# A hybrid decoder step on one core: the convolution norm's tiles added by VectorE first, two unread products taken out of the pause ahead of the experts, and convolution steps dealt out 2, 3, 4 per unit

## The chip, the cores and the metric

The kernel runs on one core of a Trainium2 chip. The metric is the device time of one execution in microseconds (us); lower is better. TensorE (PE in the profile), VectorE (DVE), ScalarE (ACT), GpSimd (POOL) and SyncE (SP) run programs of their own and meet only at semaphores.

## The reference, cut to what matters

One layer on 280 tokens of 1024 features (16 meta tokens, 256 prompt tokens, 8 samples), all in float32. The parts that the change touches:

```
u = glu_a * sigmoid(glu_b);  c = causal_conv(u, 31 taps per channel) + conv_b
mu = mean(c);  var = mean((c - mu)**2)                       # over the 1024 channels
y_a = silu((c - mu) * rsqrt(var + EPS) * ln_g + ln_b) @ w_conv_out
y_b = (groupnorm(retention(q, k, v)) * silu(g_ret)) @ w_ret_out
x += (sigmoid(gate_a) * y_a + sigmoid(gate_b) * y_b) @ w_o
x += mixture_of_experts(rmsnorm(x))                          # 16 experts, 2 per token
```

## The kernel before

Features lie on the 128 partitions, in 8 tiles of 128 (`KT`), tokens along the free dimension; 264 of the 280 tokens (`OUT`, all but the meta tokens) go through the norms.

**The mixer** is a list of 112 units (`UNITS`), each 128 output columns of a weight: 24 products of [128x128] by [128x264] (8 tiles, times high by high, high by low and low by high parts). glu is 0 to 15, q 16 to 23, k 24 to 31, v 32 to 47, gret 48 to 63, ret 64 to 79, gate_b 80 to 87, gate_a 88 to 95, cout 96 to 103, wo 104 to 111. All engines run through the same loop `for w in range(NMIX)`. ScalarE's body w begins with `hi(w + 2)` (line 755, rounds the weight of a unit two ahead into `w_hi`; it waits until TensorE is through unit w - 1, since there are three slots), VectorE's with `lo(w + 2)` (line 1086, the remainder into `w_lo`), and TensorE's unit w waits for `lo(w)`. Then come what the unit needs itself (for gate_b: a sigmoid into `sg` on ScalarE at line 864, and `yb * sg` on VectorE at line 1183) and, on VectorE, `conv_steps(conv_quota(w))` at line 1122: the convolution, 31 taps by 8 tiles = 248 steps of 128x256, is dealt out over the units by `QUOTA`, of which the first entry that is not above w counts.

**The convolution's norm** is laid between the gate units. After unit 85's steps VectorE adds the samples' columns (line 1284, eight small instructions). In unit 86 (`LN_MEAN`) TensorE multiplies the eight tiles of `conv` by a matrix of 1/1024 (`mean_d`) into one bank (line 1755), VectorE subtracts that mean (line 1290), and ScalarE squares into `ln_sq` (line 954). In unit 88 (`LN_VAR`) TensorE does the same with `ln_sq` (line 1761), ScalarE takes the root (line 957), VectorE the reciprocal (1293) and the product (1296). In unit 90 (`LN_SIG`) ScalarE applies Silu to the eight tiles (line 964). A float32 product stands as two rows in the profile, so eight of them are 16 rows.

**Ahead of the experts** lies a serial stretch: router, ranks, `find` (which rows each expert takes, line 1788), `weigh` (1798), `last_places` (1808), `to_features(0)` (expert 0's rows turned to features, line 1827), `x_parts` (their high part by ScalarE at 998, their low part by VectorE at 1423), and the first products of expert 0 (line 1837). Expert 0's rows come by an indirect DMA that GpSimd issues (line 706) once the list of rows is there. In its pauses TensorE computes products that nobody reads: `turn_over(n)`, n float32 products of 128x512 into a spare bank (line 1585, two rows each). `lo_chunk(2)` on VectorE (line 1091) makes the low part of the third block of expert weights; SyncE loads block 7 into the same buffer when it is done.

Of the kernel before, what the change touches and what calls it, by code (L numbers as in the profile page):

```python
# [6 lines left out]
KT = D // 128  # L7
# [7 lines left out]
CW = 31  # L15
# [9 lines left out]
OUT = slice(NMETA, T)  # L25
# [140 lines left out]
SLOTS = 5  # L166
STEPS = 22
LN_MEAN, LN_VAR, LN_SIG, LN_OUT = (FIRST["cout"] - n for n in (10, 8, 6, 5))
QUOTA = [(LN_MEAN, 0), (FIRST["ret"], 4), (STEP0 + 15, 1), (STEP0, 4), (FIRST["v"], 4), (FIRST["q"], 2), (4, 3), (0, 0)]
ON_AT = [max(STEP0 + 15 + f // 2, GRET + 1 + f) for f in range(ET)]  # L170


# [149 lines left out]
def build(nc, A, W, L, H2, YD, C, C2, O):  # L322
# [4 lines left out]
    with ctx:  # L327
# [3 lines left out]
        def sem(name):  # L331
            return ctx.enter_context(nc.semaphore(name))
# [113 lines left out]
        def cst(name):  # L446
            at, k = CON[name]
            return con[:, at:at + k]
# [43 lines left out]
        xg_in = [sem(f"xg_in{i}") for i in range(2)]  # L492
        y_out = [sem(f"y_out{i}") for i in range(2)]
        yy_in = [sem(f"yy_in{i}") for i in range(3)]
        gf_in = sem("gf_in")
        zeroed, vw_ready, q_ready, yhi_last, ylo_last, fin_ready, sum_done = (sem(n) for n in (
            "zeroed", "vw_ready", "q_ready", "yhi_last", "ylo_last", "fin_ready", "sum_done"))
        fin_t, fin_y, fin_ssq, fin_std, fin_h = (sem(n) for n in ("fin_t", "fin_y", "fin_ssq", "fin_std", "fin_h"))
# [17 lines left out]
        def evacuated(e, name):  # L516

            _, f, k = TILE[name]
            if f == "F":
                e.wait_ge(fin_y, 3)  # L520
            else:
                e.wait_ge({"A": act_freed, "D": dve_freed, "L": ylo_last}[f], k)
# [546 lines left out]
        def _(dve):  # L1069
# [24 lines left out]
            def by_token(half):  # L1094

                for tt, (t0, nt) in enumerate(MT):
                    dve.wait_ge(ssq_ready, 3 * half + tt + 1)
                    free(dve.tensor_copy(xk[0:nt, tt, half * 512:(half + 1) * 512], bank(("xk", half, tt))[0:nt, :]))

            convs = []  # L1100
            for p in range(4):
                for t in range(CW):
# [44 lines left out]
            for w in range(NMIX):  # L1147
# [133 lines left out]
                if w == LN_MEAN - 1:  # L1281
                    conv_steps(len(convs))
                    for f in range(KT):
                        last = dve.scalar_tensor_tensor(out=conv[:, f, TP:T], in0=u[:, f, PAD + TP:UW], scalar=cw[:, f, CW - 1:CW],
                                                        in1=csamp[:, f, :], op0=ALU.mult, op1=ALU.add)
                    last.then_inc(conv_step, 1)
                if w == LN_MEAN:
                    seen(dve, ("lm",))
                    mb = bank(("lm",))[:, OUT].rearrange("p (a t) -> p a t", a=1).broadcast_to([128, KT, N])
                    free(dve.tensor_tensor(conv[:, :, OUT], conv[:, :, OUT], mb, ALU.subtract))  # L1290
                if w == LN_VAR:
                    evacuated(dve, ("lv",))
                    link(dve.reciprocal(rstd[:, OUT], rstd[:, OUT]))
                    rb = rstd[:, OUT].rearrange("p (a t) -> p a t", a=1).broadcast_to([128, KT, N])
                    dve.wait_ge(csq_ready, 1)
                    dve.tensor_tensor(conv[:, :, OUT], conv[:, :, OUT], rb, ALU.mult).then_inc(cz_ready, 1)
                    dve.wait_ge(cz_ready, 1)
                if LN_OUT < w <= LN_OUT + 4:
# [114 lines left out]
            for i in range(2):  # L1413
                seen(dve, ("pt", i))
                free(dve.tensor_copy(pt[:, i, :], bank(("pt", i))[:, 0:N]))
            lo_chunk(2)

            def x_parts(e, rd):

# [6 lines left out]
            def experts_dve(rd):  # L1426
                n_e = rd * NE
                at = {"k": 0}

                def ahead():  # L1430

                    if at["k"] + LOOK < NCE:
                        lo_chunk(rd * NCE + at["k"] + LOOK)
                    at["k"] += 1

                if rd:
                    places(rd)
                    slot_weights(rd)
                for i in range(0 if rd else LOOK, LOOK):
                    lo_chunk(rd * NCE + i)  # L1440
                x_parts(0, rd)
                for e in range(NE + 1):
                    g = n_e + e
                    if e < NE:
                        for _ in range(2):
                            ahead()
                    if e == NE and rd == 0:
                        y_low(LAST[0], 0)
                        row_sum(0, 2, 0)
                    if e > 0:  # L1450
                        dve.wait_ge(aThi_ready, g)
                        free(dve.tensor_tensor(aT_lo[:, :, :], bank(("tr", e - 1, rd))[:, :].rearrange("p (k c) -> p k c", k=4),
                                               aT_hi[:, :, :].bitcast(f32), ALU.subtract))
                    if e + 1 < NE:
                        x_parts(e + 1, rd)
                    if e < NE:
                        for _ in range(2):
                            ahead()
                        seen(dve, ("hu", e, rd))
                        if g >= 2:  # L1460
                            seen(dve, ("tr", (e - 2) % NE, rd if e >= 2 else rd - 1))
                        evacuated(dve, ("hg", e, rd))
                        free(dve.tensor_tensor(t_f[:, e % 2, :], bank(("hu", e, rd))[:, :], sgm[:, e % 2, :], ALU.mult))
                    if e > 0:
                        for _ in range(2):
                            ahead()
# [69 lines left out]
        def _(pe):  # L1536
# [11 lines left out]
            def done(ins):  # L1548
                ins.then_inc(tile_ready, 1)
# [71 lines left out]
            for w in range(NMIX):  # L1621
# [127 lines left out]
                            ins = pe.transpose(b[0:PAD + NSAMP, f * 128:(f + 1) * 128], u[:, 4 * q + f, TP:UW], ident)  # L1749
                        done(ins)  # L1750
                if w == LN_MEAN:
                    pe.wait_ge(conv_step, KT * CW + 1)
                    b = opened(("lm",))
                    for f in range(KT):
                        ins = pe.matmul(b[:, OUT], cst("mean_d"), conv[:, f, OUT], start=f == 0, stop=f == KT - 1)  # L1755
                    done(ins)
                if w == LN_VAR:
                    pe.wait_ge(csq_ready, 1)
                    b = opened(("lv",))
                    for f in range(KT):  # L1760
                        ins = pe.matmul(b[:, OUT], cst("mean_d"), ln_sq[:, f, OUT], start=f == 0, stop=f == KT - 1)
                    done(ins)

            evacuated(pe, ("m", NMIX - 2))
            to_tokens(1)
# [75 lines left out]
            def experts_pe(rd):  # L1841
                find(rd)
                if not rd:
                    turn_over(2)
                weigh(rd)
                if not rd:
                    last_places()
                    turn_over(2)
                to_features(0, rd)
                if not rd:  # L1850
                    turn_over(1)
                for e in range(NE + 1):
                    if e < NE:
                        evacuated(pe, ("xp", e, 1, rd))
                        b = opened(("hg", e, rd))
                        for i in range(2):
                            ins = stream(b[:, :], ("g", e, i), rd, x_hi[:, e % 2, 4 * i:4 * i + 4], x_lo[:, e % 2, 4 * i:4 * i + 4],
                                         i == 0, i == 1)
                            if i == 0:
                                ins.then_inc(half_used, 1)  # L1860
                        done(ins)
                    if e > 0:

                        evacuated(pe, ("hu", e - 1, rd))
                        b = opened(("tr", e - 1, rd))
                        for k in range(4):
                            ins = pe.transpose(b[:, k * 128:(k + 1) * 128], t_f[:, (e - 1) % 2, k * 128:(k + 1) * 128], ident)  # L1867
                        done(ins)
                    if e + 1 < NE:
                        to_features(e + 1, rd)  # L1870
                    if e < NE:
                        b = opened(("hu", e, rd))
                        for i in range(2):
                            ins = stream(b[:, :], ("u", e, i), rd, x_hi[:, e % 2, 4 * i:4 * i + 4], x_lo[:, e % 2, 4 * i:4 * i + 4],
                                         i == 0, i == 1)
                            if i == 0:
                                ins.then_inc(half_used, 1)
                        done(ins)
                    if e == NE and rd == 0:
                        evacuated(pe, ("dn", LAST[0], 0, 0))  # L1880
                        for tt in (2, 0, 1):
                            opened(("fin", tt, 0))
                            done(last_part(0, tt, 0))
                    if e > 0:
                        evacuated(pe, ("tr", e - 1, rd))
                        for j in range(2):
                            b = opened(("dn", e - 1, j, rd))
                            done(stream(b[:, :], ("d", e - 1, j), rd, aT_hi, aT_lo, True, True))
# [61 lines left out]
```

## Time and profile before

| | |
|---|---|
| three runs | 814.58, 817.04, 817.72 us; median 817.04 |
| the profiled execution's own time | 814.54 us |
| its span in the profile | 812.6 us |
| TensorE busy | 96% of the span |
| VectorE, ScalarE, GpSimd busy | 81%, 63%, 12% |
| mean granted TensorE clock | 0.986 of full speed |

The span runs from the first instruction to the last on the core; the time has some 2 us around it. Busy TensorE is counted from the issue of a product to its modelled end, so 96% says that it seldom stood still, not that it did useful work all the time: the unread products count too. The granted clock has two levels, 1.2 and 2.4 GHz, shown as 0.5 and 1.0.

### The profile page before, as it was taken

The page shows a single profiled execution, that of the slowest core. Times are in us where ns is not written, and L with a number is a line of the kernel's source. Part 1 is how long each engine was busy: PE and PEld are TensorE (multiplying, and loading weights), DVE is VectorE, ACT ScalarE, POOL GpSimd, SP SyncE. Part 2 cuts the span into 40 slices and gives each one's busy share as a digit, 9 for nine tenths or more (in the row PEclk, how much of TensorE's full clock was granted, in tenths as well). Part 3 has the DMA queues.
Part 4 walks back from the last instruction along what each step waited for, and adds up shares of the span by engine and source line. Part 5 has one row for each costly group of instructions (what it writes and reads, how often), then busy time and mean ns, then how long its engine had stood idle before and what let it go on. Part 6 is the DMA issues. An engine that isn't in the chain of part 4 may idle for free.

```text
span 812.6 us, 12152 instructions
## 1 busy us (share of the span) xinstructions
PE 780.3 (96%) x4781; PEld 665.1 (82%) x4781; DVE 660.8 (81%) x885; ACT 508.2 (63%) x632; POOL 96.9 (12%) x120
## 2 busy tenths in 40 slices
PE   8989999999999999999889897999999999999994
PEld 4989999767676699999789894788888888888873
DVE  5698999767687878899567567789899889989987
ACT  7324446566667675435384362688888888888873
POOL 0100000233243200000002001011111121110000
PEclk9999999999999999999999998999999999999998
DMA  9944454688888736455248544699999999999972
GB/s 336 384 159 169 161 192 157 241 322 314 273 291 268 298 128 215 156 178 186 104 136 317 209 169 161 222 343 377 381 378 367 362 368 356 378 375 353 356 276 83
DMA packets 39173, 213.27 MB, mean 262 GB/s; under 512 B 7381, under 2 KB 7637, under 8 KB 19244
## 3 DMA queue, kind: packets, MB, share of 16 engines
q1 hardware_dynamic: 23268, 165.39, 55.0%
q0 software_dynamic: 15408, 45.71, 16.2%
q10 hardware_dynamic: 432, 1.31, 0.4%
q8 instruction: 40, 0.66, 0.3%
q14 instruction: 25, 0.20, 0.1%
HBM read 193.45 MB, written 31.65 MB: 277 GB/s over the span
## 4 chain that ended last, share of the span: by engine, by line
PE 87%; DVE 8%; ACT 2%; issue 1%; DMA 1%; DVEq 0%; ACTq 0%
PE bank L1559 36%; PE bank L1837 32%; PE bank L1671 3%; PE bank L1706 2%; PE bank L1617 2%; DVE w_lo L1086 2%; DVE conv L1122 2%; PE bank L1827 2%; PE bank L1721 1%; PE bank L1735 1%; PE bank L1742 1%; PE bank L1682 1%; PE bank L1585 1%; PE bank L1867 1%; PE bank L1755 1%
## 5 line engine op out<-in xcount | busy, mean ns | idle before, releaser
L1559 PE MATMUL bank<-h_hi,w_hi 128*128 128x264 f32 (+1 forms) x640 | 189.2, 296 | 5.1 <-DVE w_lo L1086 5.0
L1559 PE MATMUL bank<-h_lo,w_hi 128*128 128x264 f32 (+1 forms) x640 | 184.5, 288 | 0.0
L1559 PE MATMUL bank<-h_hi,w_lo 128*128 128x264 f32 (+1 forms) x640 | 184.4, 288 | 0.0
L1091 DVE TENSOR_TENSOR ring_lo<-raw,ring_hi 128x2048 fp32r<-128x2048 f32 x72 | 163.6, 2289 | 25.3 <-ACT ring_hi L762 25.3
L1086 DVE TENSOR_TENSOR w_lo<-raw,w_hi 128x1024 fp32r<-128x1024 f32 x112 | 136.8, 1223 | 42.3 <-ACT w_hi L755 42.0
L755 ACT ACTIVATE w_hi<-raw 128x1024 fp32r<-128x1024 f32 x112 | 117.9, 1052 | 74.2 <-PE bank L1559 73.8
L762 ACT ACTIVATE ring_hi<-raw 128x2048 fp32r<-128x2048 f32 x72 | 138.2, 1920 | 19.3 <-PE bank L1837 19.3
L1559 PEld LDWEIGHTS bank<-h_hi,w_hi 128*128 128x128 f32 x640 | 120.9, 189 | 10.3 <-DVE w_lo L1086 7.1
L1559 PEld LDWEIGHTS bank<-h_lo,w_hi 128*128 128x128 f32 x640 | 120.9, 189 | 0.6 <-issue 0.2
L1559 PEld LDWEIGHTS bank<-h_hi,w_lo 128*128 128x128 f32 x640 | 120.8, 189 | 0.0
L1122 DVE SCALAR_TENSOR_TENSOR conv<-u,vec,conv 128x256 f32<-128x256 f32 x240 | 101.8, 480 | 0.2
L1837 PE MATMUL bank<-ring_hi,x_hi 128*128 128x512 f32 x192 | 75.7, 394 | 0.7 <-DVE x_lo L1423 0.7
L1837 PE MATMUL bank<-ring_lo,x_hi 128*128 128x512 f32 x192 | 75.0, 391 | 0.0
L1837 PE MATMUL bank<-ring_hi,x_lo 128*128 128x512 f32 x192 | 74.9, 390 | 0.0
L1091 DVE TENSOR_TENSOR w_lo<-raw,w_hi 128x2048 fp32r<-128x2048 f32 x24 | 55.0, 2290 | 6.1 <-ACT w_hi L762 6.1
L1260 DVE SCALAR_TENSOR_TENSOR S_ring<-bank,kT,S_ring 128x512 f32<-128x512 f32 x52 | 36.0, 745 | 24.2 <-PE bank L1721 20.2
L762 ACT ACTIVATE w_hi<-raw 128x2048 fp32r<-128x2048 f32 x24 | 46.1, 1920 | 6.4 <-PE bank L1837 4.4
L1837 PEld LDWEIGHTS bank<-ring_hi,x_hi 128*128 128x128 f32 x192 | 36.1, 188 | 9.0 <-DVE x_lo L1423 1.5
L1837 PEld LDWEIGHTS bank<-ring_lo,x_hi 128*128 128x128 f32 x192 | 36.0, 188 | 7.9
L1837 PEld LDWEIGHTS bank<-ring_hi,x_lo 128*128 128x128 f32 x192 | 36.1, 188 | 7.5
L712 POOL DMA_INDIRECT y_rows<-Y,idx x14 | 21.3, 1520 | 161.1 <-ACT Y L1048 161.1
L1837 PE MATMUL bank<-ring_hi,aT_hi 128*128 128x512 f32 x96 | 37.5, 391 | 0.0
(280 smaller groups left out, 1488.9 us busy)
## 6 DMA issues: line engine op xcount, KB each, us to landing
raw<-weights SPq DMA_DIRECT2D x152, 1024.0 KB, 7.2
S_ring<-in_state_ret POOLq DMA_DIRECT2D x26, 512.0 KB, 6.7
out_ret_sample<-S_ring POOLq DMA_DIRECT2D x26, 512.0 KB, 6.4
S_five<-in_state_ret POOLq DMA_DIRECT2D x6, 512.0 KB, 4.7
out_ret_sample<-S_five POOLq DMA_DIRECT2D x6, 512.0 KB, 7.3
out_ret_prompt<-S_out POOLq DMA_DIRECT2D x8, 256.0 KB, 4.8
y_rows<-xg POOLq DMA_DIRECT2D x4, 512.0 KB, 6.8
raw<-y_rows SPq DMA_DIRECT2D x2, 1024.0 KB, 6.1
```

The costliest lines, as they stand in the source:

```text
L712: pool.indirect_dma_start(YD, bass.IndirectOffsetOnAxis(ap=idx[:, NE + e:NE + e + 1], axis=0), Y[:, e % 2, :], None, bounds_check=2 * N - ...
L755: act.activation(part_view(w_hi, w), raw_view(w), ACT.Copy).then_inc(hi_ready, 1)
L762: act.activation(ring_view(ring_hi, k), raw[raw_slot(c)][:, :].rearrange("p (k n) -> p k n", k=4), ACT.Copy).then_inc(chunk_hi, 1)
L1086: dve.tensor_tensor(part_view(w_lo, w), raw_view(w), part_view(w_hi, w).bitcast(f32), ALU.subtract).then_inc(lo_ready, 1)
L1091: dve.tensor_tensor(ring_view(ring_lo, k), raw[raw_slot(NCM + k)][:, :].rearrange("p (k n) -> p k n", k=4), ring_view(ring_hi, k).bitcast( ...
L1122: dve.scalar_tensor_tensor(out=out, in0=src, scalar=w_t, in1=out, op0=ALU.mult, op1=ALU.add).then_inc(conv_step, 1)
L1260: ins = dve.scalar_tensor_tensor(out=st, in0=bank(("vb", k, j))[:, :], scalar=kT[:, f, TP + smp:TP + smp + 1], in1=st, op0=ALU.mult, op1=A ...
L1559: ins = pe.matmul(out, a[:, k, cols], b[:, k0 + k, :], start=first and k == 0 and j == 0, stop=last and k == ks - 1 and j == 2)
L1617: ins = pe.matmul(o_samp[q:q + NSAMP, :], qm[:, 2 * h + dt, smp, :], state(2 * s + j)[:, dt, :], start=s % 4 == 0, stop=s % 4 == 3)
L1671: ins = pe.matmul(b[:, :], k_tok[0:nt, tt, dt * 128:(dt + 1) * 128], v_tok[h][0:nt, tt, :], start=tt == 0, stop=tt == 2)
L1706: ins = pe.matmul(b[:, f0:TP], v_tok[h][0:nt, tt, e0:e0 + 128], P[0:nt, col + f0 - t0:col + TP - t0], start=tt == 0, stop=tt == 2)
L1837: ins = pe.matmul(out, a[:, kk, :], b[:, kk, :], start=first and kk == 0 and j == 0, stop=last and kk == 3 and j == 2)
```

## The change

Three edits.

1. `QUOTA`: 2 convolution steps instead of 1 in units 52 to 63, 3 instead of 4 in units 64 to 79, still 4 in units 80 to 85; whatever is left is done in unit 85, as before.
2. The norm: a new VectorE function `halved` adds the eight tiles pairwise (4 + 4, 2 + 2, 1 + 1 tiles, three instructions, each waiting for the one before) into `ln_sq[:, 0]`. It is called after the last convolution step for the mean, and at the start of `LN_VAR` in unit 88 for the variance. TensorE then does one product with `mean_d` instead of eight, both times, and waits for a new semaphore `csum_ready`.
3. Ahead of the experts: `turn_over(2)` between `last_places()` and `to_features(0)` is taken out, and VectorE does `lo_chunk(2)` after `x_parts(0)` instead of before it.

```
-QUOTA = [(LN_MEAN, 0), (FIRST["ret"], 4), (STEP0 + 15, 1), (STEP0, 4), (FIRST["v"], 4), (FIRST["q"], 2), (4, 3), (0, 0)]
+QUOTA = [(LN_MEAN, 0), (FIRST["gate_b"], 4), (FIRST["ret"], 3), (STEP0 + 15, 2), (STEP0, 4), (FIRST["v"], 4), (FIRST["q"], 2), (4, 3), (0, 0)]
...
+            def halved(src):
+
+                n = KT
+                while n > 1:
+                    n //= 2
+                    ins = dve.tensor_tensor(ln_sq[:, 0:n, OUT], src[:, 0:n, OUT], src[:, n:2 * n, OUT], ALU.add)
+                    src = ln_sq
+                    if n > 1:
+                        link(ins)
+                ins.then_inc(csum_ready, 1)
...
                     last.then_inc(conv_step, 1)
+                    all_stored(dve)
+                    dve.wait_ge(conv_step, KT * CW + 1)
+                    halved(conv)
...
                 if w == LN_VAR:
+                    dve.wait_ge(csq_ready, 1)
+                    halved(ln_sq)
                     evacuated(dve, ("lv",))
                     link(dve.reciprocal(rstd[:, OUT], rstd[:, OUT]))
                     rb = rstd[:, OUT].rearrange("p (a t) -> p a t", a=1).broadcast_to([128, KT, N])
-                    dve.wait_ge(csq_ready, 1)
...
-            lo_chunk(2)
...
                 x_parts(0, rd)
+                if rd == 0:
+                    lo_chunk(2)
...
                 if w == LN_MEAN:
-                    pe.wait_ge(conv_step, KT * CW + 1)
+                    pe.wait_ge(csum_ready, 1)
                     b = opened(("lm",))
-                    for f in range(KT):
-                        ins = pe.matmul(b[:, OUT], cst("mean_d"), conv[:, f, OUT], start=f == 0, stop=f == KT - 1)
-                    done(ins)
+                    done(pe.matmul(b[:, OUT], cst("mean_d"), ln_sq[:, 0, OUT], start=True, stop=True))
                 if w == LN_VAR:
-                    pe.wait_ge(csq_ready, 1)
+                    pe.wait_ge(csum_ready, 2)
                     b = opened(("lv",))
-                    for f in range(KT):
-                        ins = pe.matmul(b[:, OUT], cst("mean_d"), ln_sq[:, f, OUT], start=f == 0, stop=f == KT - 1)
-                    done(ins)
+                    done(pe.matmul(b[:, OUT], cst("mean_d"), ln_sq[:, 0, OUT], start=True, stop=True))
...
                     last_places()
-                    turn_over(2)
                 to_features(0, rd)
```

## Rows read from the trace of the kernel before

**Rows 1.** The page: busy time, share of the span and instructions of each engine.
```profile
PE 780.3 (96%) x4781; PEld 665.1 (82%) x4781; DVE 660.8 (81%) x885; ACT 508.2 (63%) x632; POOL 96.9 (12%) x120
```

**Rows 2.** Busy time by stretch around the norm: from:to, us, engines, granted clock, DMA.
```profile
386.90:389.80 2.90, 0.03 (x1) 0.00 (x0) 2.90 (x14) 0.48 (x1) 0.00 (x0) 1.00 0.62 209
389.80:395.00 5.20, 5.17 (x17) 4.09 (x17) 1.46 (x2) 0.00 (x0) 0.00 (x0) 0.67 0.20 85
401.00:404.40 3.40, 3.40 (x19) 2.91 (x17) 2.43 (x3) 2.66 (x4) 0.00 (x0) 1.00 0.36 106
```

**Rows 3.** The chain that ended last, around the norm: start us, us, what.
```profile
388.68 1.11 DVE conv L1284 x8
389.83 5.52 PE bank L1755 x16
...
404.75 5.85 PE bank L1559 x48
...
418.78 6.10 PE bank L1559 x48
```

**Rows 4.** VectorE in order of time around the norm: start us, us, instruction, idle before.
```profile
387.01 1.67 DVE L1122 SCALAR_TENSOR_TENSOR conv<-u,vec,conv 128x256 f32<-128x256 f32 x4
...
389.69 1.22 DVE L1086 TENSOR_TENSOR w_lo<-raw,w_hi 128x1024 fp32r<-128x1024 f32 x1
390.83 0.43 DVE L1183 TENSOR_TENSOR yb<-yb,sg 128x264 f32<-128x264 f32 x1
395.39 2.35 DVE L1290 TENSOR_TENSOR conv<-conv,bank 128x2112 f32<-128x2112 f32 x1 [4.13 <-PE bank L1755]
400.73 1.23 DVE L1086 TENSOR_TENSOR w_lo<-raw,w_hi 128x1024 fp32r<-128x1024 f32 x1 [2.98 <-ACT w_hi L755]
...
402.21 1.22 DVE L1086 TENSOR_TENSOR w_lo<-raw,w_hi 128x1024 fp32r<-128x1024 f32 x1
```

**Rows 5.** ScalarE in order of time: the square and the root.
```profile
397.78 1.97 ACT L954 ACTIVATE ln_sq<-conv 128x2112 f32<-128x2112 f32 x1 [10.27 <-DVE conv L1290]
...
404.79 0.48 ACT L957 ACTIVATE rstd<-bank,con 128x264 f32<-128x264 f32 x1 [1.11 <-PE bank L1761]
```

**Rows 6.** TensorE in order of time: the first product of unit 91.
```profile
410.82 0.39 PE L1559 MATMUL bank<-h_hi,w_hi 128*128 128x264 f32 x1 [0.23 <-DVE w_lo L1086]
```

**Rows 7.** VectorE in order of time: a two-operand instruction over four tiles of 264.
```profile
281.03 1.26 DVE L1278 TENSOR_TENSOR oT<-oT,rstd 128x1056 f32<-128x1056 f32 x1
```

**Rows 8.** VectorE at the end of gret, units 62 and 63.
```profile
317.27 0.48 DVE L1122 SCALAR_TENSOR_TENSOR conv<-u,vec,conv 128x256 f32<-128x256 f32 x1
317.80 1.23 DVE L1086 TENSOR_TENSOR w_lo<-raw,w_hi 128x1024 fp32r<-128x1024 f32 x1
318.94 0.43 DVE L1152 TENSOR_TENSOR on_lo<-oT,on_hi 128x264 fp32r<-128x264 f32 x1
```

**Rows 9.** TensorE in order of time: the first product of unit 64.
```profile
319.47 0.36 PE L1559 MATMUL bank<-on_hi,w_hi 128*128 128x264 f32 x1 [0.24 <-issue]
```

**Rows 10.** The chain ahead of the experts.
```profile
506.37 3.36 PE bank L1585 x4
509.73 0.70 PE bank L1827 x4
```

**Rows 11.** Busy time by stretch ahead of the experts.
```profile
500.40:503.30 2.90, 2.90 (x5) 1.35 (x5) 2.53 (x13) 0.00 (x0) 1.35 (x2) 0.50 0.00 0
503.30:506.30 3.00, 3.00 (x20) 2.28 (x18) 0.97 (x3) 0.00 (x0) 1.27 (x1) 1.00 0.37 82
506.30:509.50 3.20, 3.20 (x5) 1.19 (x5) 2.65 (x3) 0.00 (x0) 0.00 (x0) 0.56 0.08 29
```

**Rows 12.** All engines in order of time: the read of expert 0's rows, and the moved instruction.
```profile
501.64 1.08 POOL L706 DMA_INDIRECT xg<-h_rows,idx  x1 [65.75 <-DVE idx L1384]
...
506.76 2.28 DVE L1091 TENSOR_TENSOR w_lo<-raw,w_hi 128x2048 fp32r<-128x2048 f32 x1
```

**Rows 13.** DMA issued from 501.6 to 502.0 us: what, queue, count, us from issue to landing.
```profile
xg<-h_rows,idx POOLq DMA_INDIRECT x1, 4.1
```

More of the change, by code:

```diff
@@ L494, in build @@
         yy_in = [sem(f"yy_in{i}") for i in range(3)]
-        gf_in = sem("gf_in")
+        gf_in, csum_ready = sem("gf_in"), sem("csum_ready")
         zeroed, vw_ready, q_ready, yhi_last, ylo_last, fin_ready, sum_done = (sem(n) for n in (
```

## The prediction

> **What bounds the kernel now.** I read the page first: TensorE is busy in 96% of the span, VectorE in 81% [rows 1]. So a change pays only where TensorE stands still, or where it does work that nobody needs. I then looked at the three places that the diff touches, each in the table by stretch (is TensorE busy, and at which clock), in the chain that ended last (who sets the time there), and in the order of time of each engine (what is queued behind what).
>
> Around the norm TensorE stands still from 386.9 to 389.8 us, while VectorE is busy in all 2.90 us of it; the next 5.2 us run at a mean clock of 0.67 [rows 2]. The chain there is VectorE, then the 16 rows of the mean (5.52 us), units 87 and 88, the 16 rows of the variance, and units 89 and 90 (5.85) [rows 3]. The reader should see two things. The same 16 rows fill a stretch of 5.20 us at the mean and one of 3.40 at the variance (I call unit 89's start 404.4), and the difference of 1.8 us is the clock: it fell to its lower level after the pause of 2.9 us, and did not fall at the second place, where the stretch has 1.00 [rows 2]. And at the second place TensorE went without a pause from unit 88 into the variance. So eight products there are a price, but VectorE is not late; it becomes the question whether it will be.
>
> Ahead of the experts the chain runs through the unread products [rows 10]: there, the pause is filled beyond its end.
>
> **The quotas.** Of the names and numbers in `QUOTA`: unit 52 stands at step 148 of 248 (36 by unit 15, 32 by 31, 80 by 51). Before, 12 + 64 + 24 steps follow and it is exactly full. After, 24 + 48 + 24 = 96: four steps are left over, and unit 85 does eight instead of four. One step costs 0.397 us (387.01 to 388.60 for four) [rows 4].
> - gret, units 52 to 63: one step more. VectorE has idle stretches there; TensorE is hit at one place, unit 64's first product, which waits for the low part of the fourteenth retention tile: it ended at 319.37 and the product started at 319.47 [rows 8, 9]. A second step after 317.27 ends at 318.07 instead of 317.67, and the low weight that started at 317.80 (its high part was only just there) starts at 318.07: +0.27, taken as **+0.3**. Bounds: 0 and 0.4 (a whole step).
> - ret, units 64 to 79: TensorE has no pause in it; a step less frees nothing. Cover: the units themselves. It only brings VectorE into unit 80 earlier by one step, 0.40, since two idle stretches per pair of units keep it level otherwise.
> - The convolution's end: 0.40 earlier, 4 x 0.397 = 1.59 later, so 1.19 later: the samples' columns end at 390.97 instead of 389.78 [rows 3].
>
> **The norm.** VectorE's additions are 1056, 528 and 264 elements per partition. The rows have 1.26 us for 1056 [rows 7] and 0.43 for 264 [rows 4, 8]; 528 lies between, 0.70 by the straight line. With 0.02 for each wait that is 2.45 us. Mean: ready at 393.43. One product (two rows) and unit 87 starts at about 394.0, instead of 395.0. That looks like a gain of 1.0, but TensorE is not what comes next. VectorE's body 86 still has the low weight and yb * sg (1.14 us from 389.69 to 390.83, and 0.34, by which the second's 0.43 takes the engine until the next one starts: 1.48) ahead of the subtraction, which therefore starts at 394.93 instead of 395.39: 0.46 earlier. Behind it hang, one after the other, the square (397.78), the high weight of unit 89, its low weight (400.73), yb * sg, and the low weight of unit 90, which starts at 402.21 and ends at 403.43 [rows 4, 5]. All that moves 0.46 earlier, to 402.97. Only then comes the second addition, since it stands behind both low weights in VectorE's program: 402.97 + 2.45 = 405.42. TensorE is through unit 88 by 400 to 402, so it **now waits there for 3.5 to 5.5 us**, where before it did not wait at all; and behind that wait stand all later units. Unit 89 starts at 405.8 to 406.2 (one product at the higher or the lower clock), not at 404.4.
>
> From there two chains race to unit 91. The one of VectorE: before, the root started at 404.79, 0.4 behind unit 89 [rows 5], and unit 91 at 410.82, released by its low weight after an idle of 0.23 [rows 6]. After, the root starts at 406.2 or (low clock) 406.6; reciprocal, product and low weight are as they were: unit 91 at 412.2 to 412.6, +1.4 to +1.8. The one of TensorE: 405.8 + 5.85 = 411.7 at the higher clock, and up to 1.8 more if the clock falls after this pause, 413.5, +2.7. I take **+2.0**, the middle between 1.4 and 2.7: the clock fell after a pause of 2.9 us in this trace, and this one is longer, but part of the low stretch may be over when units 89 and 90 run. From unit 90's end on (sigmoid, eight Silu, high and low weight, unit 93 at 418.78 [rows 3]) nothing is touched. Bounds: if the second addition hid entirely, seven products of 0.42 us go (3.40 / 8), with 1.0 at the mean: -3.9. If other executions have no low clock at the mean, before is 1.8 better there and the loss is up to +4.6.
>
> **Ahead of the experts.** The two unread products (four rows) take 3.36 us, at a mean clock of 0.56 [rows 10, 11]. Expert 0's rows were read at 501.64 and landed 4.1 us later, at 505.74 [rows 12, 13]; TensorE would be there at 506.37, so nothing waits for the DMA, and the transposes, at 509.73 before, start 3.36 us earlier. That VectorE's lo_chunk(2) moves is what lets this through: it ran from 506.76 to 509.04 [rows 12], and the low part of x_parts, then due at about 507.9, would have waited 1.1 us. Behind x_parts it ends at about 511.7, block 3's low part at 514; they are needed behind the first 24 products (5.7 us) and the transposes, at about 516. Block 7's load is issued 2.7 us later than before, at 511.7, and is not due before expert 1's second half, some 15 us on. Cost nothing; were the cover gone, TensorE would wait 2.3 us.
>
> Against the 3.36 stands the clock. With 3.00 of 3.00 us busy, but on 20 small products and transposes, TensorE had the lower clock in the following stretch [rows 11]. Afterwards the small products are followed by eight transposes and one unread product only, so expert 0's first products may start low. Between 0 and 1.8 us (what the low clock cost at the mean); I take 0.7, and 0.2 for transposes at the lower clock. **-2.4**. Other end: if the unread products ran at the higher clock they are only 1.7 us wide, and the landing at 505.74 leaves about 1.1 of it: +0.7 with a low clock behind.
>
> The Trainium skill, in TensorE: Matmul & The Clock Gate (Part 4: PE-mode transpose), says that transposes don't count as activity for the clock; by that rule the full 1.8 would be lost and this term would be -1.4. The rows above agree in so far as a busy stretch of small products and transposes was followed by the lower clock, but they don't separate transposes from small products.
>
> **Sum.** 0.3 + 2.0 - 2.4 = -0.1 us on the profiled execution's 814.54 us, which lies 2.5 us below the median of the three; on the median that is 817.04 - 0.1 = **816.9 us**.
>
> **Rivals.**
> 1. TensorE's products were on the path, VectorE's additions hide. For it: 14 of 16 products go. Then the norm gives -3.9, and with the experts' end at -3.2 and the quota's 0.3 the sum is -6.8: 810.2. Against it: VectorE's order, by which the second addition would have to end 3.5 us earlier than it can. It decides (faster by over 0.5%) if TensorE's wait at the variance is under 1 us.
> 2. The clock. The pauses grow (2.9 to 6.5 us at the mean, 0 to 4 at the variance) and the stretch without heavy products ahead of the experts too, while in other executions the kernel before may not have had the low stretches at 389.8 and 500.4 us [rows 2, 11]. Then the norm costs +4.6, the experts' end +0.7, with 0.3: +5.6, **822.6, slower than before**. It decides once the low clock falls on units 89 and 90 and on expert 0's first products, and the kernel before has none at the mean. For it: the other runs lie up to 3 us above the profiled one. Against it: the pauses of before were long enough to lower the clock in the one execution that I can see.
> 3. The experts' gain is given back alone: the landing or x_parts becomes what ends last, and only 0.5 of the 2.4 arrives. Sum +1.8, 818.8. For it: 505.74 is only 0.6 us ahead of TensorE.
>
> **Chances.** The forecast 0.50, the first rival 0.17, the second 0.15, the third 0.18. The 8 in 10 go from 811.5 (short of the first rival's 810.2, half of whose chance I leave out) to 821.3 (short of the second's 822.6); the forecast's own range is 814 to 819. What this measurement can tell from no change is about 0.5%, 4.1 us, so from 812.9 to 821.1 is the same: the forecast, the third rival and part of the others, 0.67. Faster takes most of the first, and a share of a luckier clock, 0.18; slower most of the second, 0.15.
>
> **What would show it.** TensorE idle 5.5 to 7 us at unit 86's end, released by VectorE's last addition; a new idle of 3.5 to 5.5 us between units 88 and 89, released by VectorE; unit 93 2 us later in the same frame; three additions of 1.26, 0.70 and 0.43; eight steps in a row in unit 85; the transposes straight behind last_places, with no DMA wait, and the first expert product 2.9 us behind them. The forecast is wrong if the variance's product doesn't wait, if the granted clock in expert 0's first products is at its lower level all through, or if the convolution doesn't end later than before.

## The result, and the profile after

| | before | changed |
|---|---|---|
| 20 runs each: lowest, median, highest | 810.36, 814.82, 819.66 us | 813.08, 818.77, 820.28 us |
| ratio of the times, 95% interval | | 1.0039 [1.0022, 1.0056] |
| profiled execution: time, span, mean granted clock | 814.54, 812.6 us, 0.986 | 814.21, 812.3 us, 0.982 |

The change makes the kernel 0.39% slower, some 3 us; the forecast was -0.1. (The forecast time, 816.9 us, is only 1.9 us off, but by luck: it stood on the 817.04 of three runs, 2.2 us above the median of twenty.) Later timings of the same changed kernel beside the kernel before gave 1.0006 [0.9991, 1.0022] and 1.0042 [1.0016, 1.0068]. One run of the kernel before in the third group of experiments, at 820.70 us, is over 1.5% above the fastest of its group and is left out of the ratios and ranges below. The profiled execution of the changed kernel is one of its shorter ones, and its span is no longer than that of before. So the trace has to be read piece by piece. None of the changed kernel's long executions, up to 820 us, was profiled.

**gret.** TensorE in order of time, the changed kernel: the first product of unit 64, which answers to [rows 9].

```profile
320.58 0.36 PE L1575 MATMUL bank<-on_hi,w_hi 128*128 128x264 f32 x1 [1.46 <-DVE w_lo L1086]
```

The wait grew from 0.24 to 1.46 us. The row names the low weight, but VectorE was through with that at 320.14; what ended last is the low part of the retention tile, which ended at 320.49 (it is the fifteenth tile, not the fourteenth as the prediction has it). VectorE ahead of it, which answers to [rows 8]:

```profile
315.44 0.88 DVE L1133 SCALAR_TENSOR_TENSOR conv<-u,vec,conv 128x256 f32<-128x256 f32 x2
316.24 1.23 DVE L1086 TENSOR_TENSOR w_lo<-raw,w_hi 128x1024 fp32r<-128x1024 f32 x1
317.37 0.43 DVE L1163 TENSOR_TENSOR on_lo<-oT,on_hi 128x264 fp32r<-128x264 f32 x1
317.71 0.50 DVE L1189 SCALAR_TENSOR_TENSOR oT<-oT,vec,sg 128x264 f32<-128x264 f32 x1
318.12 0.89 DVE L1133 SCALAR_TENSOR_TENSOR conv<-u,vec,conv 128x256 f32<-128x256 f32 x2
318.91 1.23 DVE L1086 TENSOR_TENSOR w_lo<-raw,w_hi 128x1024 fp32r<-128x1024 f32 x1
320.05 0.44 DVE L1163 TENSOR_TENSOR on_lo<-oT,on_hi 128x264 fp32r<-128x264 f32 x1
```

No row has an idle time: a unit costs VectorE 2.67 us (316.24 to 318.91) and it runs like this from 302.06 on. It is not late by one step but by all that it could not make up. In the seven loop bodies since then it has seven steps more, 7 x 0.397 = 2.78 us; before, a body took it 2.28 us and it stood idle for some 1.54 us from 302.18 to the low weight at 317.80. The difference, an estimate from these rows, is 1.24 us; measured are 1.22.

**The norm.** VectorE, which answers to [rows 4]:

```profile
387.69 3.25 DVE L1133 SCALAR_TENSOR_TENSOR conv<-u,vec,conv 128x256 f32<-128x256 f32 x8
...
392.18 1.26 DVE L1105 TENSOR_TENSOR ln_sq<-conv 128x1056 f32<-128x1056 f32 x1
393.47 1.17 DVE L1105 TENSOR_TENSOR ln_sq<-ln_sq 128x528 f32<-128x528 f32 x2
394.57 1.22 DVE L1086 TENSOR_TENSOR w_lo<-raw,w_hi 128x1024 fp32r<-128x1024 f32 x1
395.70 0.42 DVE L1194 TENSOR_TENSOR yb<-yb,sg 128x264 f32<-128x264 f32 x1
396.05 2.35 DVE L1304 TENSOR_TENSOR conv<-conv,bank 128x2112 f32<-128x2112 f32 x1
401.37 1.23 DVE L1086 TENSOR_TENSOR w_lo<-raw,w_hi 128x1024 fp32r<-128x1024 f32 x1 [2.98 <-ACT w_hi L755]
...
404.00 2.46 DVE L1105 TENSOR_TENSOR ln_sq<-ln_sq 128x1056 f32<-128x1056 f32 x3
```

TensorE's first products of the mean and of the variance, one row each:

```profile
394.70 0.81 PE L1770 MATMUL bank<-ln_sq,con 128*128 128x264 f32 x1 [6.88 <-DVE ln_sq L1105]
406.51 0.49 PE L1774 MATMUL bank<-ln_sq,con 128*128 128x264 f32 x1 [2.46 <-DVE ln_sq L1105]
```

Eight steps in a row, additions of 1.26, 1.17 for the other two and 2.46 us for all three, a pause of 6.88 us at the mean, and a new one of 2.46 at the variance, both ended by VectorE. The second addition stands behind the low weight of unit 90, as forecast. The chain and the table by stretch, which answer to [rows 2, 3]:

```profile
406.51 0.71 PE bank L1774 x2
407.22 7.41 PE bank L1575 x48
...
422.81 6.11 PE bank L1575 x48
```

```profile
387.80:394.70 6.90, 0.02 (x1) 0.00 (x0) 6.70 (x20) 0.48 (x1) 0.00 (x0) 0.71 0.41 152
394.70:400.90 6.20, 6.20 (x26) 6.00 (x27) 3.69 (x3) 2.48 (x2) 0.00 (x0) 0.50 0.00 0
401.00:403.90 2.90, 2.90 (x26) 2.84 (x24) 2.53 (x3) 1.67 (x3) 0.00 (x0) 1.00 0.29 45
...
406.50:414.60 8.10, 8.09 (x52) 8.03 (x53) 6.56 (x4) 4.14 (x5) 0.00 (x0) 0.79 0.08 19
```

Units 89 and 90 take 7.41 us instead of 5.85, at a mean clock of 0.79. Unit 87 runs at 0.50 throughout (unit 88, from 401.0 to 403.9, has 1.00 again), but that only shortens the wait behind them.

**Ahead of the experts.** The chain, which answers to [rows 10]:

```profile
502.98 3.34 PE bank L1601 x4
506.32 1.79 PE bank L1810 x12
508.11 1.05 PE bank L1820 x6
509.16 0.60 PE bank L1839 x4
...
510.41 1.30 DVE x_lo L1437 x2
511.76 5.76 PE bank L1849 x24
```

The transposes stand straight behind the small products, no DMA is waited for, and expert 0's first product comes 2.7 us after the first transpose, which started at 509.09. Here the edit pays in full.

Where the time went, from the starts of first products in the traces (us). The clock fell elsewhere in each execution; a range stands where the kernels of this study with the same instructions in a stretch gave more than one value.

| stretch | before | changed |
|---|---|---|
| unit 59 to unit 64 | 15.03 | 16.25 |
| unit 64 to the mean's product | 70.4 | 74.1 |
| from there to unit 93 | 28.95 (27.1 to 30.3) | 28.1 to 29.0 |
| first unread product behind the last unit, to expert 0's first | 24.90 (24.9 to 28.0) | 21.5 to 22.9 |

Sum against the trace of before: +1.2 +3.7 -0.8 (or 0.0) -3.4 (or -2.0) = +0.7 to +2.9. The profiled execution got 1.3 us more back in the out-projection, from unit 104 to the first unread product behind the last unit (30.3 us instead of 31.6), where before had a low stretch behind a pause of 2.86 us and it had none; that is what made its span look unchanged. Whether it is luck is not shown: all three traces of the changed kernel have 30.3 us there. Of the other kernels below with the same instructions and the same pause there, one has 30.3 and seven have 31.6 to 33.0.

### The profile page after: what moved, and what is told of

It is laid out like the page before. It is cut to its first block, busy times and chain, and to the rows that moved or that the text cites. A ratio compares the mean times of both kernels' runs of the same rounds, so it can differ in the third digit from the quotient of the medians.

```text
span 812.3 us, 12096 instructions
## 1 busy us (share of the span) xinstructions
PE 773.9 (95%) x4749; PEld 660.8 (81%) x4749; DVE 664.5 (82%) x891; ACT 508.2 (63%) x632; POOL 96.9 (12%) x120
## 4 chain that ended last, share of the span: by engine, by line
PE 82%; DVE 13%; ACT 3%; issue 1%; DMA 1%; DVEq 0%; ACTq 0%
PE bank L1849 33%; PE bank L1575 32%; DVE w_lo L1086 3%; PE bank L1687 3%; DVE conv L1133 3%; PE bank L1722 2%; PE bank L1633 2%; PE bank L1839 2%; PE bank L1737 1%; PE bank L1751 1%; PE bank L1698 1%; PE bank L1878 1%; PE bank L1758 1%; ACT w_hi L755 1%; DMA con<-constants 1%
## 5 line engine op out<-in xcount | busy, mean ns | idle before, releaser
L1575 PE MATMUL bank<-h_hi,w_lo 128*128 128x264 f32 (+1 forms) x640 | 186.3, 291 | 0.0
L1575 PEld LDWEIGHTS bank<-h_hi,w_hi 128*128 128x128 f32 x640 | 123.0, 192 | 10.4 <-DVE w_lo L1086 6.3
L1575 PEld LDWEIGHTS bank<-h_lo,w_hi 128*128 128x128 f32 x640 | 122.9, 192 | 0.6 <-issue 0.2
L1575 PEld LDWEIGHTS bank<-h_hi,w_lo 128*128 128x128 f32 x640 | 122.7, 192 | 0.0
L1575 PE MATMUL bank<-on_hi,w_hi 128*128 128x264 f32 x128 | 36.4, 285 | 1.5 <-DVE w_lo L1086 1.5
```

The costliest lines, as they stand in the source:

```text
L1575: ins = pe.matmul(out, a[:, k, cols], b[:, k0 + k, :], start=first and k == 0 and j == 0, stop=last and k == ks - 1 and j == 2)
```

## The experiments

All were timed in five rounds, the kernels of a group on one chip and beside the kernel before.

**Group 1: each edit alone, and all again.** The diffs are those of the change: `QUOTA` alone; `halved` and the two single products alone; `turn_over(2)` out and `lo_chunk(2)` behind `x_parts(0)` alone.

> Only the quotas 2, 3 and 4 are taken over, the rest is the kernel before. Theory A (VectorE falls behind: its debt in gret, its wait at the variance): unit 64 starts about 1.1 us later because VectorE runs without a pause from unit 57 to 63, and the mean's eight products start another 1.2 later since unit 85 has eight steps. Sum +2.3 us, ratio 1.003. Theory B (the clock: the loss is low-clock stretches that fall on useful products, and not the waits): under 1 us from the waits, but a wider spread of times than the kernel before has.

> Only the norm's additions on VectorE are taken over; quotas and the stretch ahead of the experts are those of before. Theory A: the second addition is late all the same, TensorE waits for it between units 88 and 89 for about 3 us; unit 93 starts 1.5 to 3 us later than before; sum +1.5 to +3, ratio 1.002 to 1.004. Theory B: the waits alone would be about +1, and the time depends on whether units 87 to 90 run at the lower clock, +1.8 for each low stretch that falls on them: the two kinds of execution differ by 2 us or more. Rival of the forecast (TensorE's products were the price): -3.9.

> Only the two unread products are taken out and the low part of block 2 is made behind x_parts. Theory A: -3.4 us as in the profiled execution of the changed kernel, ratio 0.996, in nearly all executions. Theory B: the gain is given back in most executions by a lower clock in expert 0's first products: sum between -1.4 and +1, ratio 0.998 to 1.001, with two groups of times.

> The changed kernel once more, for a second profile of it: most of its executions take about 820 us, the one that was profiled 814. Theory A: the profile shows the same waits as the first, and the time is within 1.5 us of the sum of the three parts alone. Theory B: if this profile is of a slow execution, it has at least two low-clock stretches more than the first, on the norm's units or on expert 0's products, and the waits are the same.

| | runs | median | ratio, 95% interval |
|---|---|---|---|
| quotas alone | 6 | 817.82 | 1.0047 [1.0029, 1.0065] |
| norm alone | 12 | 818.11 | 1.0025 [1.0002, 1.0047] |
| ahead of the experts alone | 12 | 812.54 | 0.9984 [0.9960, 1.0009] |
| the changed kernel | 12 | 814.93 | 1.0006 [0.9991, 1.0022] |
| before | 29 | 814.40 | |

Two parts cost, one gives. But the parts do not add up: their ratios make 1.0056, some 4.6 us, and the changed kernel in the same group has 1.0006, 0.5 us. That misses the 1.5 us which theory A allowed, and nothing here explains it; the second profile of the changed kernel has the same waits as the first (6.9 us at the mean, and 3.7 instead of 2.5 at the variance).

The quotas' stretches are 16.25 us from unit 59 to 64, as in the changed kernel, and the mean's product comes 71.52 us behind unit 64 instead of 70.4. The wider spread that theory B expected of them did not show (six times within 2.5 us). The norm alone makes TensorE wait twice:

```profile
PE bank L1769 <- DVE ln_sq L1105: 5.5, 1, 5.5
PE bank L1773 <- DVE ln_sq L1105: 3.0, 1, 3.0
```

The third edit did not give its 3.4 us in all executions. Its times are seven from 807.13 to 813.01, and five from 816.33 to 816.97. The profile fell among the five; two stretches of it:

```profile
509.00:514.00 5.00, 5.00 (x17) 3.03 (x16) 2.43 (x6) 1.93 (x3) 0.60 (x1) 0.50 0.03 11
514.00:519.70 5.70, 5.70 (x23) 4.63 (x23) 4.39 (x2) 2.91 (x2) 0.39 (x1) 0.87 0.62 194
```

From 495.0 to 514.0 TensorE was busy nearly all the time and had the lower clock all through. The stretch from the first unread product to expert 0 took 24.77 us, as long as before the edit (24.90). So theory B holds for this edit in the execution that was profiled. That it holds for the other four long ones is inferred: all five have a mean granted clock of 0.975, the seven short ones 0.984 to 0.993.

**Group 2: filling pauses, and half of the norm.**

```
 (changed kernel)                       (third edit alone, "filled")
+turn_over(6)   # unit 86               -turn_over(2)   # before find
 pe.wait_ge(csum_ready, 1)              +turn_over(5)
...
+turn_over(3)   # unit 88
 pe.wait_ge(csum_ready, 2)

(best: the filled one, and turn_over(3) before unit 86's eight products and before unit 104)
(mean only: norm's change alone, without halved(ln_sq), eight products for the variance)
```

> The changed kernel with unread products in the two pauses that it makes: six ahead of the wait for the first sum, three ahead of the wait for the second (5.2 of 6.9 us and 2.6 of 3.7 us, at the higher clock). Theory A (the loss is VectorE's lateness): no change against the changed kernel, since the waits end when they did. Theory B (the clock that the pauses lower is part of it): units 87 to 90 run at the higher clock, unit 93 starts 1.5 us earlier against the mean's product, and the executions' mean clock rises from 0.977 towards 0.983; the time falls by 1 to 2 us, ratio to the kernel before 1.000 to 1.002.

> The edit ahead of the experts alone, with three more unread products before the search for the rows (in a pause of 3.0 us that is there anyhow), so that the clock is high when the small products come. Theory B: the group of slow executions of this edit alone (816 to 817 us) becomes smaller or goes, median 810 to 811, ratio 0.994 to 0.996. Theory A: as the edit alone, 812.5, both groups.

> The kernel before with the edit ahead of the experts, and unread products in three pauses: three before the mean's products in unit 86, three before unit 104, three more before the search for the rows. Quotas and norm as before. Theory B: the low stretches after the pauses at 389.8, 455.5 and 500 us go, 1.5 us each, beside the 3.4 us of the edit: 807 to 810, ratio 0.991 to 0.995. Theory A: as the edit alone, 812.5.

> The norm's change alone (quotas and the rest as before), and of it only the mean's addition: the variance is summed by eight products again. Theory A: TensorE has no pause between units 88 and 89, unit 89 starts 1 to 1.5 us earlier after the mean's product than with both additions (12.5 us behind it there), and unit 93 likewise; time 1 to 2 us below the norm's change alone, at or below the kernel before. Theory B: the same, and 1.5 us more where the pause had lowered the clock. If neither, the second addition was not what cost.

| 12 runs each | median | lowest, highest | ratio, 95% interval |
|---|---|---|---|
| changed kernel, norm's pauses filled | 817.06 | 814.17, 819.95 | 1.0031 [1.0006, 1.0057] |
| third edit, search's pause filled | 811.21 | 808.91, 816.80 | 0.9972 [0.9946, 0.9997] |
| third edit, three pauses filled | 810.13 | 808.34, 811.99 | 0.9951 [0.9928, 0.9974] |
| norm alone, mean only | 814.24 | 813.16, 818.66 | 1.0020 [0.9997, 1.0044] |
| before (35 runs) | 813.96 | 810.10, 819.68 | |

The first is a miss of theory B. The mean granted clock rose from 0.977 to 0.983 as it expected, and unit 93 came no earlier (28.08 us behind the mean's product, against 28.11). The lower clock was gone from unit 87, which hides behind the wait anyway, and it still fell on unit 89. The pauses were not filled to their end, though: TensorE still stood idle for 1.74 us ahead of the mean's product and for 2.70 us ahead of the variance's. What a full filling would give, this run does not show:

```profile
386.60:393.70 7.10, 5.38 (x14) 2.16 (x13) 6.90 (x21) 0.48 (x1) 0.00 (x0) 1.00 0.42 148
400.00:405.50 5.50, 2.83 (x9) 1.04 (x7) 5.01 (x6) 3.32 (x5) 0.00 (x0) 1.00 0.49 179
405.50:413.60 8.10, 8.07 (x52) 8.01 (x53) 6.56 (x4) 4.14 (x5) 0.00 (x0) 0.79 0.07 16
```

The second has two long executions of twelve, where the edit alone had five; its median is just above the 810 to 811 expected. The third has none left: its highest time is below the median of before, and its ratio is just above the 0.991 to 0.995 expected. In it the mean's product comes 70.38 us behind unit 64, as before (70.36); TensorE stands idle for 0.35 us of that wait instead of 2.90. So low stretches behind the pauses were a price of the kernel before too, in the executions that had them: from the mean's product to unit 93 the third takes 27.24 us, before 28.95. The second and the third also show TensorE wait for expert 0's rows to land (0.42 and 0.45 us), which the changed kernel does not; the first transposes of the third:

```profile
505.00 1.09 PE L1831 MATMUL bank<-con,xg 128*128 128x128 f32 x8 [0.45 <-DMA xg<-h_rows,idx]
```

The fourth says in the trace which half of the norm's change costs. Its chain has no wait at the variance:

```profile
391.10 1.25 PE bank L1768 x2
392.34 7.70 PE bank L1573 x48
400.05 3.56 PE bank L1773 x16
403.61 5.85 PE bank L1573 x48
```

The variance's first product comes 8.79 us after the mean's instead of 11.81 with both additions. But the seven products more take up nearly all of that: unit 89 starts 12.15 us after the mean's product instead of 12.48, 0.3 us earlier and not the 1 to 1.5 expected. Unit 93 comes at 26.54 instead of 28.11. So of the 1.6 us that the second addition costs, the wait itself is 0.3, and most of the rest is the low clock on units 89 and 90 behind it (5.85 us here, 7.41 in the changed kernel). The times do not settle it: the ratios are 1.0020 and 1.0025 with intervals that overlap, and at or below before, as expected, it is not. By the means it is about 1.5 us (815.07 and 817.35, where before had 814.26 and 815.03 in the two groups).

**Group 3: the quotas.**

```
-(STEP0 + 15, 1), ...                             # 2, 4, 4: nothing else changed
+(STEP0 + 15, 2), ...
(best with 2, 4, 4: the best above with these quotas, and without the unread products in unit 86)
(old quotas: the changed kernel with the QUOTA line of before)
```

> The kernel before with 2 convolution steps in units 52 to 63 and still 4 from unit 64 on, so that the convolution is through in unit 82 instead of 85. The debt theory (VectorE cannot make up a second step per unit between units 57 and 63) expects unit 64 about 1.2 us late as with 2, 3 and 4, but the pause of 2.9 us ahead of the mean's products gone, and the low clock behind it too: -1.7 to -3.3 us, ratio 0.996 to 0.998. The rival (the second step in gret is what costs, wherever the rest goes) expects +1.2 or more.

> The best kernel so far (edit ahead of the experts, unread products ahead of unit 104 and of the search for the rows) with 2 and 4 steps instead of unread products ahead of the mean. Debt theory: 1 to 2 us below the best so far, 808 to 809.5. Rival: 811.

> The changed kernel with the quotas of before; norm and pause as changed. If the quotas cost what the two stretches show (1.2 at unit 64 and 1.1 at the convolution's end) it is 2.3 us below the changed kernel, about 815 to 816, and at most 1 us above the kernel before. If the quotas are hidden behind the wait at the variance, it is as slow as the changed kernel.

> The changed kernel once more, beside the one with the old quotas. 816 to 819; most of its executions should fall into two groups, by whether expert 0's first products run at the lower clock (21.5 against 24.8 us from the first unread product behind the last unit to expert 0's first product).

| | runs | median | ratio, 95% interval |
|---|---|---|---|
| before with 2, 4, 4 | 12 | 813.58 | 0.9995 [0.9971, 1.0020] |
| best with 2, 4, 4 | 8 | 807.67 | 0.9924 [0.9890, 0.9959] |
| changed kernel, old quotas | 12 | 815.03 | 1.0006 [0.9981, 1.0031] |
| changed kernel | 12 | 817.12 | 1.0042 [1.0016, 1.0068] |
| before | 30 | 814.19 | |

With the old quotas, beside it in the same group, the changed kernel is 2.1 us faster by the medians (2.8 by the means), where 2.3 were expected, and its unit 64 waits as little as before:

```profile
319.34 0.36 PE L1575 MATMUL bank<-on_hi,w_hi 128*128 128x264 f32 x1 [0.23 <-issue]
```

With 2, 4 and 4 steps unit 64 is as late as with 2, 3 and 4 (16.25 us behind unit 59), but the convolution is through in time, and the mean's eight products run without a pause before them, at the full clock:

```profile
386.30:389.70 3.40, 3.40 (x19) 2.91 (x17) 1.07 (x2) 0.48 (x1) 0.00 (x0) 1.00 0.34 142
```

The mean's product comes 67.10 us behind unit 64 instead of 70.4. Alone this does not show in the time, and the -1.7 to -3.3 us expected were missed: the interval is some 2 us to either side of none, and its profiled execution had the lower clock for 20 us ahead of the experts (28.04 us to expert 0 instead of 24.90), where the pauses were as before. On top of the filled pauses the ratio is 0.9924, 0.76% below the kernel before, against 0.9951 with the old quotas. It is the best version of this study, but the two were timed in different groups and their intervals overlap, so what the quotas add is likely and not shown. The changed kernel's twelve times, 813.93 to 821.67, do not fall into the two groups that were expected of them.

## Why the prediction was right or wrong

- **The gret step failed.** The prediction gave "+0.3" and called "0.4 (a whole step)" its upper bound. It was 1.22. The working moved the last step alone; the same extra step comes in each of the seven loop bodies ahead of the wait, and VectorE, which before went from 302.2 to about 311 without idling, cannot make up 0.4 in each. The bound should have been the steps added since VectorE last stood idle, less the idle time up to the wait. The old quotas in the changed kernel take this away, and 2.1 us of the time with it, together with the later end of the convolution. That end was forecast 1.19 later and is: 71.52 us behind unit 64 instead of 70.36 with the quotas alone.
- **The norm, mechanism right, size off.** The first sum was forecast ready at 393.43; the mean's product came at 394.70, of which 1.11 is unit 64's later start. The new wait at the variance, its place behind unit 90's low weight and its releaser were right (2.46 us in this trace, less than the 3.5 to 5.5 of the forecast, since unit 87 at the lower clock filled part of it: 5.6 us instead of 3.1; 2.98 in the norm alone). The term "+2.0, the middle between 1.4 and 2.7" was mis-sized by its clock: the trace has +2.9 (unit 93 at 422.81 against 418.78, less 1.1), because unit 89's low stretch fell on the path: units 89 and 90 took 7.41 us instead of 5.85. Each of the six traces with both additions has a low stretch on unit 89 (4.4 to 5.2 us instead of 3.1). I had taken half. And +2.9 is against one execution of before: from unit 64 to unit 93 the kernels with its instructions there took 97.6 to 100.5 us, the changed one 102.2 to 103.1.
- **Ahead of the experts, right on average.** -2.4 was forecast. The traces that have this edit with the norm's show -3.4, three times -2.6, and -2.0; the one of the edit alone shows about 0. The clock was the doubt, and it is what splits the executions. That lo_chunk(2)'s new place costs nothing held in all: TensorE waited for it in none.
- **The Trainium skill**, in TensorE: Matmul & The Clock Gate (Part 4: PE-mode transpose), says that transposes don't count as activity. The edit's own traces go both ways: expert 0's products behind eight transposes ran at 1.00 in the changed kernel's and at 0.87 in the edit's alone. By the rule the term would have been -1.4 always, and no trace has that: the term varies from -3.4 to about 0. None of them separates the transposes from the small products ahead of them.
- **The profiled execution as a base.** The prediction took it as the kernel. In 94 runs of the kernel before in the three groups the time runs from 808.25 us at a mean granted clock of 0.992 to 819.68 at 0.976, with a correlation of -0.88. The forecast's sum of -0.1 would be 0.9 more with gret's measured size and another 0.9 with the norm's, +1.7; the measured ratios are 0.5, 3.2 and 3.4 us.
- **The rivals.** The first (TensorE's products on the path, faster) fell: TensorE waits at the variance in all six traces with both additions. The second (the clock) holds as a part: the kernel before has low stretches too, so its full +5.6 did not come. The third did not occur in the form named: in the changed kernel no DMA was waited for (with the search's pause filled, TensorE waited 0.4 to 0.6 us for the rows). But its size, the gain given back alone, came by the clock in part of the executions.

The main cause of the slowdown is shown: VectorE, given more work in gret and in unit 85, ends its steps later, by 1.22 us at unit 64 and 1.16 at the mean, and the old quotas give 2.1 us back. The norm's additions add 1.6 us by the traces, most of it low clock behind the new wait at the variance; the times alone do not resolve that. What stays open is what the long executions have that the profiled ones lack. An estimate from the mean clocks: at 0.973 of 818 us the lower level held for some 44 us, in the profiled execution, at 0.982 of 812 us, for some 29. Where those 15 us lie no trace shows, nor why the parts do not add up; filling part of the norm's pauses did not bring the time back, and no experiment here holds the clock high throughout.

## What to carry to other kernels

When a little work is added to each turn of a loop on an engine that is near its limit, the delay is the sum over all turns since it last stood idle, not one turn's worth. Work moved off a busy engine is worth nothing if the sum of it lands in another engine's queue behind work that waits for this very step; look where in that queue it will stand. And before filling or emptying a pause, look at the clock behind it in several executions: an unread product is waste where the pause ends before it, and can pay where TensorE waits anyway: three filled pauses did here, two half-filled ones did not.

## What the runs showed of the hardware

The time of one and the same kernel, the one before, spreads over more than 11 us and goes with its mean granted clock (808.25 us at 0.992, 819.68 at 0.976). The third edit alone reached 816.97; with unread products in three pauses the highest time was 811.99. A low clock that falls on a unit which ends in a wait costs nothing: unit 87 at 0.50 in the changed kernel, and at 1.00 with the pauses half filled, leaves the variance's product 11.81 us behind the mean's. The same pause does not always do the same: ahead of the mean's eight products TensorE stood idle for 2.9 us in three traces, and the products took 5.2 us in the one of before, 6.4 with the third edit alone and 3.5 with the search's pause filled as well. And in the third edit alone TensorE was busy in all 5.00 us of a stretch of transposes, small and unread products, and the granted clock stayed at 0.50 in it.
